# Eight tiles of x kept on the chip, w_in brought in row slabs, and the pooling map folded into w_out

**Profiler page.** One profiled execution on the slowest core, in us unless ns is written; L12 is line 12 of the kernel. 1 busy time (PEld: TensorE's weight loads), 2 busy tenths in 40 slices (PEclk: granted clock), 3 DMA queues, 4 the chain that ended last, 5 costly groups with the idle time before them and its releaser, 6 DMA issues.

```text
span 816.6 us, 12922 instructions; the slowest of 8 cores (807.3 to 816.6 us)
## 1 busy us (share of the span) xinstructions
PE 766.3 (94%) x4972; PEld 462.1 (57%) x5020; DVE 343.6 (42%) x750; ACT 288.2 (35%) x736; POOL 211.7 (26%) x278
## 2 busy tenths in 40 slices
PE   2789999899899999999999999999999999999997
PEld 1567777565555554555545555455554775466643
DVE  3383777776765431513224223322323333332125
ACT  1374778677552231223312222122311232222133
POOL 1274777556631122300320003200120003200010
PEclk9787999999999999999999999999999999999999
DMA  8999699944259798922440223202340035222001
GB/s 158 179 211 200 126 215 234 199 136 146 100 125 192 170 163 199 172 49 81 126 108 16 71 71 105 68 17 71 80 124 0 18 97 127 46 64 56 1 2 64
DMA packets 71182, 89.54 MB, mean 110 GB/s; under 512 B 36488, under 2 KB 52746, under 8 KB 71121
## 3 DMA queue, kind: packets, MB, share of 16 engines
q0 software_dynamic: 22800, 32.02, 24.9%
q1 hardware_dynamic: 47313, 56.04, 23.4%
q10 hardware_dynamic: 1008, 0.65, 0.4%
HBM read 89.01 MB, written 17.66 MB: 131 GB/s over the span
## 4 chain that ended last, share of the span: by engine, by line
PE 67%; DMA 2%; DVE 2%; issue 1%; POOL 1%; ACT 1%; SPq 0%; ACTq 0%; DVEq 0%; POOLq 0%
PE PS L612 19%; PE PS L589 17%; PE PS L596 17%; PE PS L687 6%; PE PS L571 2%; PE PS L677 1%; DMA pT<-pbf 1%; DMA y_p<-xn 1%; DMA xn<-sc_x 1%; POOL hb L1476 0%; DVE PS L1293 0%; ACT sig_x L980 0%; PE PS L661 0%; DVE xn L1297 0%; PE PS L532 0%
## 5 line engine op out<-in xcount | busy, mean ns | idle before, releaser
L589 PE MATMUL PS<-hT,wg 128*128 128x384 bf16 (+2 forms) x1056 | 179.2, 313 | 3.0 <-ACT sg L914 2.4
L596 PE MATMUL PS<-hT,wu 128*128 128x384 bf16 (+2 forms) x1056 | 179.1, 313 | 0.8 <-DVE actT L1247 0.8
L589 PEld LDWEIGHTS PS<-hT,wg 128*128 128x128 bf16 x1056 | 102.2, 98 | 60.5 <-ACT sg L914 3.2
L596 PEld LDWEIGHTS PS<-hT,wu 128*128 128x128 bf16 x1056 | 103.2, 98 | 55.2 <-DVE actT L1247 1.0
L1247 DVE TENSOR_TENSOR actT<-PS,sg 128x384 bf16<-128x384 f32 (+2 forms) x116 | 60.2, 519 | 153.8 <-PE PS L596 142.6
L914 ACT ACTIVATE sg<-PS 128x384 f32<-128x384 f32 (+2 forms) x116 | 53.1, 458 | 147.4 <-PE PS L589 116.6
L438 PE MATMUL PS<-hT,wA 128*128 128x256 bf16 (+1 forms) x576 | 77.7, 293 | 3.8 <-DMA wA<-w_in 3.8
L1420 POOL TENSOR_SCALAR stats<-stats 128x1 f32<-128x1 f32 (+1 forms) x50 | 12.5, 251 | 241.8 <-ACT hb L820 104.6
L1464 POOL TENSOR_TENSOR Pn<-Sb,stats 128x768 bf16<-128x768 f32 (+3 forms) x36 | 47.3, 1315 | 83.6 <-DVE stats L1206 77.9
L438 PEld LDWEIGHTS PS<-hT,wA 128*128 128x128 bf16 x576 | 59.1, 104 | 15.7 <-issue 4.2
L892 ACT ACTIVATE Sb<-Sb,stats 128x193 f32<-128x193 f32 (+3 forms) x132 | 57.6, 444 | 21.6 <-DVE stats L1192 20.6
(11 more groups left out here) (170 smaller groups left out, 944.7 us busy)
## 6 DMA issues: line engine op xcount, KB each, us to landing
xn<-x_p SPq DMA_DIRECT2D x16, 512.0 KB, 7.0
xr<-x_p SPq DMA_DIRECT2D x16, 512.0 KB, 6.0
sc_x<-xr SPq DMA_DIRECT2D x16, 512.0 KB, 7.4
xn<-sc_x SPq DMA_DIRECT2D x16, 512.0 KB, 4.0
xn<-sc_x POOLq DMA_DIRECT2D x11, 512.0 KB, 4.6
y_p<-xn SPq DMA_DIRECT2D x11, 512.0 KB, 2.6
wg<-w_gate POOLq DMA_DIRECT2D x4, 1024.0 KB, 17.6
wu<-w_up POOLq DMA_DIRECT2D x4, 1024.0 KB, 23.8
```

Source lines behind the costliest of these rows:

```text
L589: m = pe.matmul(PF[gbank][:, 0:n], wg[blk][:, k, cc:cc + 128], hT2[:, k, 0:n], start=(k == 0), stop=(k == 7))
L596: m = pe.matmul(PF[ubank][:, 0:n], wu[blk][:, k, cc:cc + 128], hT2[:, k, 0:n], start=(k == 0), stop=(k == 7))
```

**Timings so far.**

- time, median of 3 runs: 816.42 us (816.13 to 817.04)
- time of the profiled execution: 818.43 us
- its span on the slowest core (core 4): 816.6 us
- spans of the 8 cores: 807.3 to 816.6 us
- PE busy: 766.3 us, 94%
- DVE, ACT, POOL busy: 343.6, 288.2, 211.7 us
- DMA: 89.54 MB

**Computes.**

```
h = rmsnorm(x); z = h @ w_in            # w_in 1024 x 1280 -> q 512 | k 128 | v 128 | u 512
a = windowed attention(q, k, v), chunks of 64 rows, window 128, relative bias, one sink per head
for g, w in enumerate((2, 4, 8, 16)):   # four groups of 128 pooling channels
    diff = (sum of the last w rows of u) / min(pos + 1, w) - u
    m[g] = diff @ w_pool[g]             # 128 x 128
m = concat(m) * pool_scale
x = x + rmsnorm(concat(a, m) @ w_out)   # w_out 1024 x 1024, its lower 512 rows are for m
x = x + rmsnorm((silu(h2 @ w_gate) * (h2 @ w_up)) @ w_down)     # h2 = rmsnorm(x)
x = x + sigmoid(x @ w_ple_gate) * (p @ w_ple)
```

**Change tried.** X kept, w_in in slabs, the map folded.

- **x.** Tiles 0 to 7 get buffers of their own (xe), which lie in the memory of gate and up blocks 2 and 3. They are loaded once; the norm reads them, the residual sum is formed in them, x1 is stored from them, and the norm of x1 for tiles 0 to 2 reads them where they are. Tiles 8 to 16 go as before through xn and xr.
- **Gate and up weights.** Blocks 0 and 1 are started in steps 6 and 13, block 2 in step 24 and block 3 in step 28, after the x1 tiles that lie there have been stored (and, for block 3, normed). Block 4 and w_down keep their steps.
- **w_in.** Four slabs of 256 rows with all 1280 columns, started one behind the other without a wait. Slot 0 is computed slab by slab in five banks and bank 2 for v (`first_slot`). Tiles 2 and 3 are loaded without a wait, and their norm and transposes stand between slab 1 and slab 2 (before: in step 0).
- **The map.** `pool_map`, `pool_copy` and plT are gone. Once, in steps 4 to 6, wpl (w_pool with the scale) is transposed, and `fold` multiplies each group with its 128 rows of w_out; ACT copies the product back over these rows of wo. The differences dT, now two buffers, then go into w_out's product directly. w_out is loaded in two halves, the pooling rows first. The first w_out product waits for the four folds.
- The bias tables Hk are read in two longer pieces per half; the norm of x1 for tiles 0 to 2 is one step earlier; POOL computes the root for x tile 5 ahead of the normalisation of item 2; in steps 6, 10 and so on the transposes of an item stand within the w_out product of the same step.

```diff
+    xe = [nc.alloc_sbuf_tensor_at("xe%d" % t, [128, 1024], F32, offset=16512 + (24576, 24576 + 32768, 16384, 16384 + 32768)[t // 2] + 4096 * (t % 2)) for t in range(8)]
...
+            def first_slot(kp):
+
+                pe.wait_ge(ld_wA[kp], 16)
+                for z in ZG[0]:
+                    bank = P.bank(("z", 0, z))
+                    for j, oc in enumerate(z):
+                        wc = (oc if oc < 5 else oc + 1) * 128
+                        for k in (2 * kp, 2 * kp + 1):
+                            m = pe.matmul(PF[bank][:, j * 256:(j + 1) * 256], wA[:, k, wc:wc + 128], hT[0][:, k, 0:256], start=(k == 0 and j == 0),
+                                          stop=(k == 7 and j == len(z) - 1))
...
-            def pool_map(s):
...
+            def wpl_transposes():
...
+            def fold(gi):
+
+                if gi == 0:
+                    pe.wait_ge(a_wplT, 1)
+                    pe.wait_ge(ld_wop, 16)
+                for hf in range(2):
+                    bank = next(rows_ring)
+                    for sm, v in P.take(("fold", gi, hf), bank, (a_fold, gi + 1)):
                         pe.wait_ge(sm, v)
...
+                    pe.matmul(PF[bank], wplT[:, gi, :], wo[:, 4 + gi, hf * 512:(hf + 1) * 512], start=True, stop=True).then_inc(full[bank], 1)
...
+                    pe.wait_ge(a_fold, 4)
+                pe.wait_ge(d_dt, N_dt[WINDOWS[s][-1], 3])
...
+            def fold_copy(gi):
+                full_of(("fold", gi, 0)); full_of(("fold", gi, 1))
+                act.activation(out=wo[:, 4 + gi, :], in_=PQ[3], func=AF.Copy).then_inc(a_fold, 1)
...
-            pool.dma_start(out=wA[:, :, 0:640], in_=w_in_v[:, :, 0:640]).then_inc(ld_wA[0], 16)
+            for kp in range(4):
+                pool.dma_start(out=wA[:, 2 * kp:2 * kp + 2, :], in_=w_in_v[:, 2 * kp:2 * kp + 2, :]).then_inc(ld_wA[kp], 16)
...
-                if n in (4, 8, 12, 16):
-                    load_gate_up(n // 4 - 1)
+                if n in (6, 13):
+                    load_gate_up((n - 6) // 7)
+                if n == 24:
+                    for t in range(4, 8):
+                        pool.wait_ge(*x1_stored(t))
+                    load_gate_up(2)
```

More of the change, by code:

```diff
@@ L366, in build_program @@
         ld_wd = [sem("ld_wd%d" % i) for i in range(3)]
+        ld_xe = [sem("ld_xe%d" % t) for t in range(8)]; st_xe = [sem("st_xe%d" % t) for t in range(8)]
         ld_xn = [sem("ld_xn%d" % i) for i in range(3)]
@@ L439, in proj, with take_first_slot @@
                 m.then_inc(full[bank], 1)
+            def take_first_slot():
+                for z in ZG[0]:
+                    bank = next(ring)
+                    done = (a_qk, N_qk[0, z[-1] if z != (1, 2) else 1, 0]) if z[0] < 5 else (d_u, N_u[0, z[0], 0])
+                    for sm, v in P.take(("z", 0, z), bank, done):
+                        pe.wait_ge(sm, v)
+                P.take(("v", 0), 2, (a_v, 2))
+                P.place["v", 1] = P.place["v", 0]
+                pe.wait_ge(d_hT["n1"], 2)
+            def first_slot(kp):
+                pe.wait_ge(ld_wA[kp], 16)
+                for z in ZG[0]:
+                    bank = P.bank(("z", 0, z))
[4 more added lines that the diff above has]
+                                          stop=(k == 7 and j == len(z) - 1))
+                    if kp == 3:
+                        m.then_inc(full[bank], 1)
+                for t in range(2):
+                    for k in (2 * kp, 2 * kp + 1):
+                        m = pe.matmul(PF[2][:, t * 128:(t + 1) * 128], hT[0][:, k, t * 128:(t + 1) * 128], wA[:, k, 640:768], start=(k == 0 and t == 0),
+                                      stop=(k == 7 and t == 1))
+                if kp == 3:
+                    m.then_inc(full[2], 1)
             def v_rows(t):
@@ L569, in w_out_rows @@
                     for j in range(8):
-                        src = aT[s % 2] if j < 4 else plT[s % 2]
+                        if item is not None and (hf, j) == (1, 4):
+                            p_transposes(item)
+                        src = aT[s % 2] if j < 4 else dT[s % 2]
                         m = pe.matmul(PF[bank][0:b_ - a, :], src[:, j % 4, a:b_], wo[:, j, hf * 512:(hf + 1) * 512], start=(j == 0), stop=(j == 7))
@@ L722, in tensor @@
                     scores(n)
+                if n == 0:
+                    bank = next(ring)
+                    for sm, v in P.take(("hks",), bank, (d_bias, 3)):
+                        pe.wait_ge(sm, v)
+                    pe.wait_ge(ld_hks, 16)
+                    pe.matmul(PF[bank][:, 0:144], j2[:, 1, :], Hks[:], start=True, stop=True).then_inc(full[bank], 1)
                 if 0 <= n - LAG - 1 < NITEM:
                     p_times_v(n - LAG - 1)
-                if n == 0:
-                    norm_transposes("n1", 2, next(ring))
-                    norm_transposes("n1", 3, next(ring))
-                    v_rows(0)
-                    v_rows(1)
-                    for z in z_of(0, 5, 7):
-                        proj(0, z)
+                if n == 6:
+                    fold(3)
                 if i < 7:
@@ L740, in tensor @@
                 if rows_first:
-                    w_out_rows(WO_AT[n])
-                if 0 <= n - LAG < NITEM:
+                    w_out_rows(WO_AT[n], n - LAG)
+                elif 0 <= n - LAG < NITEM:
                     p_transposes(n - LAG)
-                if 1 <= i < 9 and cc == 0:
-                    pool_map(i - 1)
+                if n == 4:
+                    wpl_transposes()
+                if n == 5:
+                    fold(1)
                 if cc != 0 and n in TR1_AT:
@@ L758, in tensor @@
                         v_rows(2 * i + 2 + cc // 2)
+                if n in (4, 5):
+                    fold(2 * n - 8)
                 for c in GU_AT.get(n, ((), ()))[1]:
@@ L1017, in scalar @@
                     exps(n)
[L1018 to L1019 removed]
+                if n == 4:
+                    wplT_copy()
+                if n == 5:
+                    fold_copy(1)
                 if n == 0:
@@ L1511, in gpsimd @@
                     normalise(n - 1)
-                if cc != 1 and n in HB1_AT:
+                if not (cc == 1 and n > 1 or n == 3) and n in HB1_AT:
                     rstd("n1", HB1_AT[n])
```

261 lines of the change are left out of this document (137 added, 124 removed).

**Predicted.** PE, full from 280 us, gains only by an earlier start. Core 4: -5 + 4 - 4.8 - 1.5 - 3.6 = -10.9, to 805.7; core 6, slowest, -7.3, to 808.6; +1.8 execution, -2.0 median: 808.4 us, range 802 to 814.5.

**After the run.** Run time went down by 0.66%.

The kernel after takes 811.57 us (median of 8 runs, 810.87 to 815.08); the kernel before took 817.1 in the same comparison (median of 7 runs). The ratio is 0.9934 (95% interval 0.9916 to 0.9952), so it is faster by 0.66%, some 5.4 us. The forecast was 808.4, with 802 to 814.5 as its range. In some executions the cores of one die run at a lower clock; these are left out of every ratio and median. The profiled execution took 811.88 us, its slowest core 810.1.

What follows compares the result with a forecast made beforehand.

Steps and rivals of the forecast that it cites:

- Last slab at 30.5 us, item 1 at 36.0: At the start: w_in's last slab at 30.5 us, not 34.19, and item 1's scores at 36.0, 5.3 us earlier.
- Item 1 to tile 4's transposes 7.3 us, step 4 3.9 us earlier: Before step 4: this stretch takes 7.3 us against 6.0, losing 1.4 of 5.3, so step 4 starts 3.9 earlier.
- Fold +4, tile 5's gap -1.1, one slot's map -0.5: +2.4 in steps 4 to 7: Steps 4 to 7: the fold adds 4 us, tile 5's gap gives back 1.1, one slot's map saves 0.53.
- rival D: First fold: w_out's pooling rows come late and hold PE, +12 us, to 820; chance 0.06.
- Map -4.8, ACT's waits -1.5: In the slots: dropping the map's matmuls saves PE 4.8 us, and PE's waits for ACT at transposes fall by 1.5.
- The wait for xr -3.6 on core 4, nothing on core 6: Keeping x removes a PE gap of 3.61 us at 157.66 on core 4; core 6 had no such gap.
- Nothing of that part is changed, so its length stays.: From 280 us to the end: PE busy 523.85 of 537 us, length unchanged; the kernel gains only by starting it earlier.
- rival E: Gate and up weights come late (block 4, from step 38 on): some 5 us, 813; chance 0.05.
- Rival B: Steps 4 to 7: the clock holds at full, giving 803 us; chance 0.12.
- A: Rival: PE stays at 1.2 GHz from the last slab through step 4, +8.9 us, to 817; chance 0.08.
- the main case's range: Whole kernel: the likeliest case, 805 to 812 us, likeliest at 808.4; chance 0.57.
- the offset: Whole kernel: the median taken 2.0 us below the profiled execution, from 810.4 to 808.4 us.

Runs made afterwards that it cites:

- e2: The kernel after without fold and map (w_pool's transposes, folding matmuls and copies left out, so not the layer's result): 810.0 us, ratio 0.9890 to the kernel before.
- e3: The kernel after with slot 0's first window sum on POOL moved from step 0 to step 1: 812.7 us, ratio 0.9932 to the kernel before.
- e12: e10 with slot 0's window sums on POOL one step later each: 808.0 us, ratio 0.9896 to the kernel before.
- e9: The kernel after once more, unchanged: 812.6 us, ratio 0.9916 to the kernel before.
- e1: The kernel after with the pooling map per slot again in place of the fold: 810.1 us, ratio 0.9896 to the kernel before.
- e7: The kernel after with tile 5's scaling behind tile 0's residual and tile 16's transposes behind tile 13's down-projection: 808.25 us, ratio 0.9872 to the kernel before.
- e5: The kernel after with w_in in two column halves and slot 0 computed whole, as before: 815.4 us, ratio 0.9967 to the kernel before.
- e10: The kernel after with w_pool's transposes and copy earlier, plus the two moves of e7: 807.4 us, ratio 0.9856 to the kernel before.
- e6: The kernel before with only its gate/up weights issued in steps 6, 13, 24 and 28: 829.4 us, ratio 1.0136 to the kernel before.

**Why the prediction was right, and where not.**

*Last slab at 30.5 us, item 1 at 36.0.* Near. PE takes the last slab up at 31.7 on core 1 (32.0 in the mean), 1.2 later than predicted, without a wait, behind the bias product, and at full clock: 2.13 us for 18 matmuls, where the sum had 4.1 for the 22. The two misses cancel, which is luck: item 1 is at 35.3 in the mean, 6.0 earlier for the 5.3 predicted. The rule of the Trainium skill that the prediction weighed ("TensorE: Matmul & The Clock Gate", section "HAM oscillation — how this bites in real kernels") speaks of a burst that is shorter than the wait for the next. On core 1 only one wait was that long, 2.51 us, and the slab behind it ran at 1.2 GHz (3.74 us); behind 0.78 and no wait they ran at 2.4 (2.14 and 2.13). Other cores do not follow it: in e2, core 3, a slab behind 3.22 us ran at full clock (2.14), and in e3, core 5, one behind 1.01 at half (3.97). The last slab, for which the prediction took 1.2 GHz, took 2.13 or 2.14 us on every core of every profile with slabs.

*Item 1 to tile 4's transposes 7.3 us, step 4 3.9 us earlier.* This step failed. It took 8.5 us on core 1, and the whole stretch grew by 3.3 us and not by 1.4, so that only 2.6 of the 6.0 won were left at step 4, where 3.9 were forecast. The prediction laid POOL's window sum ahead of the normalise, but took DVE's own work beside it at its old lengths; the copy of 1.69 us was missing, and so was the lower clock behind the wait (2.77 us for sixteen projections, 1.91 before). Moving the sum (e3) gave back 0.9 us of the 3.3, and moving all the sums (e12) 1.7; the rest was not traced. The Trainium skill says it in "GPSIMD Engine Reference", section "1. Specifications": POOL shares its SBUF interfaces with the vector engine and contends with some of its forms. The trace agrees in that DVE's copy took 1.69 us beside POOL's sum and 0.15 without it.

*Fold +4, tile 5's gap -1.1, one slot's map -0.5: +2.4 in steps 4 to 7.* Measured +3.1, and +1.5 in e9. Tile 5's gap fell from 2.26 to 0.40 us on core 1. The fold's PE wait was for ACT's copy of wplT behind item 4's exponentials (2.21 us) and not for w_out's rows, so rival D did not come; and e2 shows that the fold's price cannot be read apart from the clock.

*Map -4.8, ACT's waits -1.5.* Both are what the map costs, and e1 measures them together: 5.2 us from step 8 on, where the terms make 5.8. In the fall of ACT's waits from e1 to the kernel after (PE's for aT, 3.8 to 2.8 us between 84 and 300 us) the second is 1.0. The slots went from 22.51 to 21.91 us.

*The wait for xr -3.6 on core 4, nothing on core 6.* The wait went, on cores 1, 3 and 4, which had it. But a term was missing: between the kernel before and e1, which share the map, the part from step 8 to the first down-projection fell by 6.7 us on core 4 and by 2.9 on core 6, so about 3 us on both are not in the sum. On core 6 most of them are PE's waits between 84 and 300 us: for aT 5.1 us before and 3.8 in e1, and one of 0.7 for columns of x1 (hT) and one of 0.5 for PnT that are gone. The items' transposes now stand inside w_out's products and the norm of x1 comes a step earlier, neither of which the prediction costed; no run separates the two.

*"Nothing of that part is changed, so its length stays."* This is the step that failed most. The prediction asked for 6 to 11 us at the start of the full part; the mean was 9.1. On core 4 the first down-projection came 12.9 us earlier, more than the 10.9 of the sum; on core 6 11.3, where the sum had 7.3. From there to the end core 4 needed 513.4 us where it had needed 507.1, core 6 510.1 for 508.0. So the two misses pull against each other, and that the total still came near is in part luck: core 4 gained 2.0 us too much ahead of this part and lost 6.3 in it. PE arrived earlier by more than two chains of loads did, even where their first load started as much earlier. One is at the start of group 1 (e7). The other is tile 16: on POOL and ACT, in the kernel after,

```profile
679.84 0.62 POOL L1564 DMA_DIRECT2D xn<-sc_x  x1 [0.30 <-POOL hb L1557]
```
```profile
686.78 1.06 ACT L884 ACTIVATE hb<-xn 64x1024 bf16<-64x1024 f32 x1 [8.04 <-DMA xn<-sc_x]
```

a load that ACT can use 7 us after its issue (5.3 to 7.0 by core), where the kernel before had 4.3 to 6.7; PE then stands 2.67 us, and the clock is lower behind it. Why this load is later in some kernels with the same instructions around it is open: e5, with the fold and a slower start, has PE waits of 0.2 to 3.1 us there, e1 of 0 to 1.7.

*No product waited for wg or wd*, so rival E did not come. Rival B did not either (0.80 to 0.95 of the clock over 50 to 84 us by core), though in e1 core 6 held 1.00 there. Nor did A: the last slab ran at full clock. The time stayed in the main case's range (805 to 812). Of the 3.2 us that the forecast was too low, 1.5 are the slowest core (810.1, where the sum had 808.6), for the reasons above. The other 1.7 are the offset: the prediction took the median 2.0 us below the profiled execution, as before, and this time the two are 0.3 apart (811.88 and 811.57).

**What to carry to other kernels.**

A start won ahead of an "unchanged" part is worth only what every chain into that part wins too: list the loads, norms and residuals that meet the engine at its next boundaries, and ask of each how far its end moves. Look at where the one-time work of folding a small map into a weight lies: here, in a stretch with waits and a lowered clock, it took back 1.6 to 4.2 of the 5.2 us saved, and the map with reordered boundaries was within 1.2 us of the best. Two edits can be one: late weights alone cost 11 us, and with kept rows no wait for them was left. And profile the same kernel twice before reading a difference of 1 or 2 us in one stretch.

**What the runs showed of the hardware.**

- The granted clock can set the length of a stretch with waits: steps 4 to 7 took 26.5 us at 1.00 and 31.3 at 0.84 in the same program (e1, cores 6 and 4), and with 1.9 us less ahead of them they were 3.3 us longer (e12 against e10).
- A DVE copy of four fp32 columns took 1.69 us beside a POOL addition of 1080 columns, and 0.15 without it.
- Beside a pair of weight loads of 2 MB, a store of 512 KB and the reload behind it took 8.5 and 9.1 us, where they took 2.6 and 5.4 before, and ACT waited 11.65 us for them (e6, core 0).
